# Stick-breaking sums as pairs of fp32r matmuls on a high and a low part, with a 256-column last block

## The reference, cut to the part that the change touches

The program computes two layers of a decoder trunk on 512 positions of width 1024. Each layer has four token mixers side by side (block-sparse attention, a state-space model, a gated delta rule, stick-breaking attention), a gated merge and a feed-forward part. The change touches the stick-breaking mixer alone: four heads of width 64, and for each query t and key k < t a weight sigmoid(z) times the product of (1 - sigmoid) over the keys between k and t. In logarithms that is a reverse sum of softplus(z) over the keys.

## Time and profile before

| | |
|---|---|
| median of the runs | 2020.96 us (2015.9, 2020.96, 2021.32) |
| the profiled execution's own time | 2015.61 us |
| span of that execution (first to last instruction) | 2013.7 us |
| granted TensorE clock, mean | 0.983 |
| PE busy | 1921.9 us, 95% of the span |
| DVE, ACT, POOL busy | 1097.7 (55%), 802.5 (40%), 441.2 us (22%) |
| stick-breaking stage, layer 1 | 340 to 416 us of the span |
| stick-breaking stage, layer 2 | 1336.5 to 1412.5 us of the span |

### The profile page before, as it was taken

The page is one execution under the profiler, slowest core; times in us unless marked ns, Lnnn a source line. Parts: engine busy times, 40 slices in busy tenths (PEclk is TensorE's granted clock), DMA queues, the critical chain, the costliest instruction groups (busy, mean ns, idle before and its releaser), DMA issues.

```text
span 2013.7 us, 26307 instructions
## 1 busy us (share of the span) xinstructions
PE 1921.9 (95%) x10340; PEld 1525.6 (76%) x10340; DVE 1097.7 (55%) x1704; ACT 802.5 (40%) x1256; POOL 441.2 (22%) x254
## 2 busy tenths in 40 slices
PE   7999799999999999999999988999999999999999
PEld 5678687677777888888877777866777788888887
DVE  6955566643485555543359255765343845555422
ACT  5443653643253322222253436445432533223221
POOL 3446222142170000000045271321411800000000
PEclk9999999999999999999999989999998999999999
DMA  5331122121162232232342211221212523232233
GB/s 197 118 116 53 43 71 94 63 77 69 58 240 91 94 98 99 94 108 96 115 168 86 93 48 50 88 94 48 79 63 89 209 84 105 94 102 97 97 103 104
DMA packets 60977, 196.14 MB, mean 97 GB/s; under 512 B 10560, under 2 KB 11072, under 8 KB 58816
## 3 DMA queue, kind: packets, MB, share of 16 engines
q1 hardware_dynamic: 44832, 152.13, 22.9%
q10 hardware_dynamic: 16032, 42.41, 5.6%
HBM read 175.65 MB, written 18.87 MB: 97 GB/s over the span
## 4 chain that ended last, share of the span: by engine, by line
PE 79%; DVE 10%; ACT 4%; POOL 3%; issue 2%; DMA 2%; POOLq 0%; SPq 0%; ACTq 0%; DVEq 0%; PEldq 0%
PE bank L506 22%; PE bank L508 21%; PE bank L507 21%; PE bank L959 2%; PE bank L886 2%; PE bank L1003 2%; DVE arena L2062 1%; DVE wL L1513 1%; DMA raw<-weights 1%; PE bank L895 1%; POOL wL L2134 1%; PE bank L867 1%; DVE arena L1556 1%; PE bank L948 1%; PE bank L876 1%
## 5 line engine op out<-in xcount | busy, mean ns | idle before, releaser
L506 PE MATMUL bank<-hH,wH 128*128 128x512 f32 (+1 forms) x1536 | 617.0, 402 | 22.4 <-DVE hL L1522 9.7
L508 PE MATMUL bank<-hH,wL 128*128 128x512 f32 (+1 forms) x1536 | 604.1, 393 | 0.0
L507 PE MATMUL bank<-hL,wH 128*128 128x512 f32 (+1 forms) x1536 | 603.6, 393 | 0.0
L2134 POOL TENSOR_TENSOR wL<-raw,wH 128x1024 fp32r<-128x1024 f32 (+1 forms) x114 | 275.2, 2419 | 1070.0 <-ACT wH L1107 1069.9
L1107 ACT ACTIVATE wH<-raw 128x1024 fp32r<-128x1024 f32 (+1 forms) x276 | 287.9, 1045 | 258.7 <-PE bank L508 215.9
L506 PEld LDWEIGHTS bank<-hH,wH 128*128 128x128 f32 (+1 forms) x1536 | 290.3, 189 | 101.4 <-issue 26.7
L508 PEld LDWEIGHTS bank<-hH,wL 128*128 128x128 f32 (+1 forms) x1536 | 289.8, 189 | 64.9 <-issue 0.8
L507 PEld LDWEIGHTS bank<-hL,wH 128*128 128x128 f32 (+1 forms) x1536 | 290.6, 189 | 60.9 <-issue 2.1
L1513 DVE TENSOR_TENSOR wL<-raw,wH 128x1024 fp32r<-128x1024 f32 x162 | 214.1, 1321 | 211.7 <-ACT wH L1107 211.0
L506 PE MATMUL bank<-hidH,wH 128*128 128x512 f32 x352 | 139.7, 397 | 0.0
L508 PE MATMUL bank<-hidH,wL 128*128 128x512 f32 x352 | 138.5, 394 | 0.0
(11 more groups left out here) (424 smaller groups left out, 2628.9 us busy)
## 6 DMA issues: line engine op xcount, KB each, us to landing
raw<-weights SPq DMA_DIRECT2D x279, 512.0 KB, 3.7
gates<-gst ACTq DMA_DIRECT2D x64, 256.0 KB, 2.4
gload<-gates ACTq DMA_DIRECT2D x16, 1024.0 KB, 7.4
arena<-weights ACTq DMA_DIRECT2D x10, 512.0 KB, 5.7
xT<-x SPq DMA_DIRECT2D x4, 512.0 KB, 6.8
pj<-weights ACTq DMA_DIRECT2D x4, 512.0 KB, 4.3
out<-xT SPq DMA_DIRECT2D x8, 256.0 KB, 4.2
sbv<-weights ACTq DMA_DIRECT2D x2, 512.0 KB, 5.8
```

Of the source, the lines that this page charges most:

```text
L506: mm(out, a[0], b[0], start=start, stop=False)
L507: mm(out, a[0], b[1], start=False, stop=False)
L508: return mm(out, a[1], b[0], start=False, stop=stop)
L2134: tt_(l, x, h.bitcast(F32), SU).then_inc(slab_taken[i % RING], 1)
```

```diff
+        sums_w = sb("sums_w", [P, 2, P], F32R)
...
+        sbH = sb("sbH", [P, NT, S], F32R, at="arena", skip=4 * 4096)
+        sbL = sb("sbL", [P, NT, S], F32R, at="arena", skip=4 * 6144)
...
                     def sb_sums(n):
                         h, kb = n // 4, 3 - n % 4
-                        pe.wait_ge(*of("sp_masked", n + 1))
+                        pe.wait_ge(*of("sp_low", n + 1))
                         if n >= 2:
                             pe.wait_ge(*of("d_ready", n - 1))
                         out = PS[4 + n % 2]
                         for j in range(kb, NT):
-                            last = mm(out[:, P * (j - kb):S - P * kb], cst("ge") if j == kb else ones,
-                                      sb_sp(h, j)[:, P * j:S], start=(j == kb), stop=(j == NT - 1), skip_group_check=True)
+                            c = P * min(j, 2)
+                            to = out[:, c - P * min(kb, 2):S - P * min(kb, 2)]
+                            w = sums_w[:, 0 if j == kb else 1, :]
+                            mm(to, w, sb_high(j)[:, c:S], start=(j == kb), stop=False, skip_group_check=True)
+                            last = mm(to, w, sb_low(j)[:, c:S], start=False, stop=(j == NT - 1),
+                                      skip_group_check=True)
...
                             act(e, e, ACT.Ln, bias=1.0).then_inc(q["sp_ln"], 1)
+                        for n in now:
+                            a.wait_ge(*of("sp_masked", n + 1))
+                            if h:
+                                a.wait_ge(*of("cum_ps", 4 * h))
+                            kb = 3 - n % 4
+                            act(sb_high(kb)[:, P * kb:S], sb_tile(n)[1], ACT.Copy).then_inc(q["sp_high"], 1)
                         fill(FILL["sb"][h])
...
+                        v.tensor_copy(sums_w[:, 0, :], cst("ge"))
+                        v.tensor_copy(sums_w[:, 1, :], ones)
...
-                            v.wait_ge(*of("sp_ready", n - 3))
+                            v.wait_ge(*of("sp_low", n - 3))
...
-                        stt(sb_sp(h, kb)[:, r], sb_z(h, kb)[:, r], 0.0, sb_e(n)[:, r], ALU.max, A_).then_inc(q["sp_ready"], 1)
+                        stt(sb_e(n)[:, r], sb_z(h, kb)[:, r], 0.0, sb_e(n)[:, r], ALU.max, A_).then_inc(q["sp_ready"], 1)
...
+                    def sb_softplus_low(n):
+                        kb = 3 - n % 4
+                        r = slice(P * kb, S)
+                        v.wait_ge(*of("sp_high", n + 1))
+                        tt_(sb_low(kb)[:, r], sb_e(n)[:, r], sb_high(kb)[:, r].bitcast(F32), SU).then_inc(q["sp_low"], 1)
...
+                        at = P if kb == 3 else 0
+                        stt(z, PS[4 + n % 2][:, at:at + S - P * kb], -1.0, z, M, A_).then_inc(q["d_ready"], 1)
...
+                    for x in (sb_high(3), sb_low(3)):
+                        ts(x[:, 2 * P:3 * P], ones, 0.0, None, M)
...
                                 sb_softplus(n)
                                 sb_softplus_mask(n)
+                                if n % 4:
+                                    sb_softplus_low(n - 1)
+                            sb_softplus_low(4 * h + 3)
```

More of the change, by code:

```diff
@@ L122 @@
              "sbz_ps": 16, "sc_cmp_ps": 2, "sc_ps": 32, "silu_ready": 6, "skk_ps": 4, "skq_ps": 4, "sm_ps": 1,
[L123 to L129, removed]
+             "sm_ready": 1, "sp_exp": 16, "sp_high": 16, "sp_ln": 16, "sp_low": 16, "sp_masked": 16,
+             "sp_ready": 16, "sq_ready": 16, "sq_sum": 8, "sqk_ready": 4, "ss_ps": 2, "st_ready": 17,
+             "su_ps": 4, "t_cos": 3, "t_ps": 12, "t_ready": 11, "t_sin": 4, "tanh_ready": 6, "tr_ps": 4,
+             "tr_taken": 4, "trig_done": 6, "u_chunks": 4, "u_copied": 13, "u_ready": 23, "u_zeroed": 3,
+             "vn_ps": 4, "vn_ready": 4, "vt_ps": 1, "vt_ready": 1, "wexp_ready": 16, "wt_ps": 4, "wt_ready": 4,
+             "x_ready": 2, "xo_ready": 8, "y5_ps": 2, "y5_ready": 2, "y5_sq": 2, "y5_tanh": 4, "y_copied": 11,
+             "y_ps": 14, "y_ready": 12, "z_copied": 16, "z_tanh": 2}
 PK = {}
@@ L286, in program @@
             gy_ready s5_done
-            sbz_ps z_copied nb_ready sp_exp sp_ln sp_ready sp_masked cum_ps d_ready d_masked wexp_ready sbpv_ps sb_done
+            sbz_ps z_copied nb_ready sp_exp sp_ln sp_ready sp_masked sp_high sp_low cum_ps d_ready d_masked wexp_ready sbpv_ps sb_done
             qn_ready rot_ps t_sin t_cos rot_ready kdup_ready vt_ps vt_ready
@@ L420, in sb_z, with sb_high, sb_low @@
             return arena[:, 2048 * (h % 2) + S * kb:2048 * (h % 2) + S * kb + S]
-        def sb_sp(h, kb):
-            return arena[:, 4096 + 2048 * (h % 2) + S * kb:4096 + 2048 * (h % 2) + S * kb + S]
+        def sb_high(kb):
+            return sbH[:, kb, :]
+        def sb_low(kb):
+            return sbL[:, kb, :]
         def sb_e(n):
@@ L1923, in sb_softplus @@
                         v.wait_ge(*of("sp_ln", n + 1))
-                        if h >= 2:
-                            v.wait_ge(*of("cum_ps", 4 * h - 4))
-                        stt(sb_sp(h, kb)[:, r], sb_z(h, kb)[:, r], 0.0, sb_e(n)[:, r], ALU.max, A_).then_inc(q["sp_ready"], 1)
+                        stt(sb_e(n)[:, r], sb_z(h, kb)[:, r], 0.0, sb_e(n)[:, r], ALU.max, A_).then_inc(q["sp_ready"], 1)
                     def sb_softplus_mask(n):
-                        h, kb = n // 4, 3 - n % 4
-                        c = slice(P * kb, P * kb + P)
+                        c = slice(P * (3 - n % 4), P * (3 - n % 4) + P)
                         v.wait_ge(*of("sp_ready", n + 1))
-                        tt_(sb_sp(h, kb)[:, c], sb_sp(h, kb)[:, c], cst("lt"), M).then_inc(q["sp_masked"], 1)
+                        tt_(sb_e(n)[:, c], sb_e(n)[:, c], cst("lt"), M).then_inc(q["sp_masked"], 1)
+                    def sb_softplus_low(n):
[3 more added lines that the diff above has]
+                        tt_(sb_low(kb)[:, r], sb_e(n)[:, r], sb_high(kb)[:, r].bitcast(F32), SU).then_inc(q["sp_low"], 1)
                     def sb_weight(n):
@@ L1937, in sb_weight @@
                         z = sb_z(h, kb)[:, P * kb:S]
-                        stt(z, PS[4 + n % 2][:, 0:S - P * kb], -1.0, z, M, A_).then_inc(q["d_ready"], 1)
+                        at = P if kb == 3 else 0
+                        stt(z, PS[4 + n % 2][:, at:at + S - P * kb], -1.0, z, M, A_).then_inc(q["d_ready"], 1)
                     def sb_weight_mask(n):
```

## The result

The changed kernel takes 2023.72 us (median of 18 runs, 2018.61 to 2028.21), the kernel before, measured beside it, 2015.61 us (18 runs, 2013.56 to 2021.32). The ratio is 1.0039, 95% interval 1.0031 to 1.0048: some 8 us **slower**, just above the 0.3% that can be told from no change. The 2020.96 us of three runs, on which the forecast of 2025.0 stood, was a high median. That the absolute time came out near the forecast is therefore luck; the difference is the thing to explain: 4.0 us were forecast, 8.1 measured.

The account below looks back on a forecast made before the run. PE was taken to bound the kernel, busy 95% of the span. Per layer 1.4 - 0.1 - 0.2 + 0.9 = 2.0 us late, 4.0 for both, gave 2025.0 us on the 2020.96 median; range 2016.0 to 2030.0.

Parts of the forecast that it names:

- The saving of PE: Third and fourth groups of a head's sums take 2.12 us instead of 3.45, 1.33 us less per head.
- The loop's stations: Times within a middle head, counted from its mark (start of the filler tile behind a head's sums); next mark at 15.6 us.
- first head: First score to first mark: 1.4 us late, from added copies, two slab splits, and zero fills taken at 0.3 us.
- second step: First to second mark: 15.6 us, 0.1 less than the 15.74 before, PE's saving being spent in a new wait.
- third step: Second to third mark: 15.6 us, 0.2 less than the 15.84 before.
- last step: Third to fourth mark: 13.5 us, 0.94 late, with DVE's first-weight mask held by POOL's split.
- to the next stage: Last mark to the next stage's first matmul: nothing late behind the values but by the same shift.
- the clock: Rival, chance 0.20: PE's new pauses halve the clock for 6.8 us stretches, 1.7 us in each layer's last head; 2028.4 us.
- the sign of being wrong that the prediction names: Among the listed signs of a wrong forecast: stretches of half the clock in the stage.
- DVE ahead of POOL in the last head: Rival, chance 0.25: DVE's mask starts before POOL's split, last step near 11.3 us, -0.1 us per layer, time 2020.8.
- Weight loads that show: Rival, chance 0.04: full-height matmuls in the sums each cost 0.107 us more, 12 us in all, time 2037.
- The saving arrives: Rival, chance 0.09: the loop loses its 2.2 us wait, PE bounds again, 1.33 us saved for eight heads, 2010.4.

Follow-up runs that it names:

- the run with PE kept busy: Changed kernel plus matmuls whose result nobody reads in PE's waits ahead of the third score and the third and fourth groups of sums: 2017.07 us, ratio 1.0002.
- The run with POOL's part held back: Changed kernel, but POOL starts the slab's low part behind heads 2, 3 and 4 only after DVE masked that head's last weight: 2021.17 us, ratio 1.0025.
- the first four experiments: POOL's part held back 2021.17 us, ACT's split one head later 2010.56, the kernel before with that split 2010.50, changed kernel with PE kept busy 2017.07.
- the run with the early split and PE kept busy: Changed kernel with ACT's slab split moved ahead of the weights' last exponential, one head later, and fewer unread matmuls in PE's waits: 2006.99 us, ratio 0.9957.
- the kernel before with the same split: Kernel before the change, with ACT's slab split moved one head later, ahead of the weights' last exponential: 2010.50 us, ratio 0.9976.

## Why the prediction was right and wrong

**Right: what bounds the stage.** The saving of PE came in full: the third and fourth group take 2.18 us, 2.12 were forecast. It was spent in waiting, as forecast, but in two places: 1.44 us ahead of the third group, which DVE ends, and 0.87 ahead of the third score, where the forecast had one wait of some 2.2 us. The loop's stations behind the mark at 362.62: first softplus 3.54 (forecast 3.62), POOL 9.51 (9.36), last absolute value done 13.41 (13.27), third group 13.76 (13.51).

**Mis-sized: the terms of the sum.** From the run with PE kept busy, against the kernel before:

| term, layer 1 | forecast | measured |
|---|---|---|
| first head | +1.4 | 25.28 - 23.72 = +1.56 |
| second step | -0.1 | 15.94 - 15.74 = +0.20 |
| third step | -0.2 | 16.09 - 15.84 = +0.25 |
| last step | +0.9 | 13.88 - 12.57 = +1.31 |
| to the next stage | 0 | 8.64 - 8.76 = -0.12 |
| sum | +2.0 | +3.2 |

In the middle steps three small things were left out, 0.33 us together: the first low part waits 0.16 us for its copy on ACT (367.61), the third group starts 0.35 and not 0.24 behind the last absolute value, and the groups take 0.06 more. They lie one behind the other with POOL's hold, so each counts. The zero fills took 0.27 us (0.3 forecast). The run with POOL's part held back bears the hold out: there the second step is 0.6 us shorter and the last 2.0.

**Wrong: the clock, left out of the forecast and made a rival at 0.20.** The working says that "in the first three heads the 2.2 us of wait take up a slow tile", and prices a fall at 1.7 us in the last head of each layer. The falls came in the first, third and last head of layer 1 and in the first and second head of layer 2. The longest of each layer, 6.8 us, lies on the first head's sums (in layer 1 on its last scores too). One in layer 2 lies on a front tile. The others lie on third and fourth groups and, in layer 1, on the last tile, all of which stand behind the wait or on the path. Against the run with PE kept busy they made the stage 4.1 and 3.1 us longer. So the step that failed is the one that lets the waits of the first three heads take up the slow work, and with it the clock's cost of nothing in the sum; half the clock in the stage is also the sign of being wrong that the prediction names. The rival was built on a pause of 3.4 us; in the middle heads the clock fell behind waits of 0.9 and some 1.5 us. That the rival's number, 7.4 us more than before, is close to the 8.1 measured is luck too: it has one fall in the last head of each layer, which came in layer 1 alone.

**How it adds up.** In the profiles the order costs 3.2 and 3.4 us and the clock in the stage 4.1 and 3.1, together 13.8 us. The rest of the program is 6.6 us shorter (1854.0 against 1860.6), with 51 us of half clock there in place of 68. The rest varies between profiles by several us either way (1853 to 1861 in ten profiles, its half clock from 51 to 72). Of the 6.6 us, 3.6 lie ahead of the first score of layer 1, which the change does not touch but for two copies; in the ten profiles that score comes at 336.0 to 341.6. So the single profile is no measure of what the change does to the rest.

The runs tell more. Taken from the mean clock (twice what is missing to 1, times the span), the time at half clock in the whole program rose from 72 to 83 us. Among the 18 runs of the changed kernel, a run with 1 us more at half clock took 0.28 us more (a fit through their times and clocks; 0.27 among the 30 runs of the kernel before beside the first four experiments). By this estimate the clock accounts for 3.1 of the 8.1 us and 5.0 are left for the order, of which 4.0 were forecast. The run with PE kept busy doesn't fit as well: it stands 1.6 us above the kernel before, with 66 us at half clock in place of 72, which leaves 3.3 us for the order, where its stages are 6.6 longer. Where the other 3.3 us come back stays open; no run was made for that.

**The other rivals.** DVE ahead of POOL in the last head: fell by 0.04 us (405.67 against 405.71). By the Trainium skill ("SBUF — State Buffer", section "SBUF: two separate sides") whichever of the two starts first keeps the shared ports for its whole instruction; the trace agrees, with the mask held for 2.46 us in both layers. Weight loads that show: fell, 256 columns stand 0.12 us apart (376.80, 376.92). By the Trainium skill ("TensorE: Matmul & The Clock Gate", sections "LDWEIGHTS (loading the stationary operand)" and "The mechanism") a load of 128 columns takes 107 ns and overlaps a running matmul only in other row groups. The estimate worked from that, 107 ns more on each full-height matmul, isn't borne out in this stream: with 256 columns and more hardly any of the load shows. The saving arrives: not in the change as it is, but in part in the run with the early split and PE kept busy (3.5 us below the kernel before with the same split, 10.6 forecast).

## What to carry to other kernels

Work that is taken from the engine that bounds a stage becomes a wait if the other engines' lists need as long; price the new wait twice, as time and as granted clock on what stands behind it. Where an in-order list puts a slab's split ahead of the next step's inputs, look for a pause of both engines that the split can fill (here the one ahead of a table change), and move it there before the saving is judged. A wait that can't be removed may be filled with matmuls that nobody reads, a little shorter than the wait; here that brought 6.7 us. And compare the rest of the program between profiles before a gain or a loss is put down to the stage that was edited.

## What the runs showed of the hardware

- In the changed kernel the clock fell to 0.50 in one middle head of each layer (the third in layer 1, the second in layer 2) behind two waits of PE of 0.9 and some 1.5 us. The other middle head has the same waits and stayed at 1.00. In the profile of the kernel before, with one wait of 0.6 to 0.8 us in such a head and 3.45 us of work in its third and fourth group in place of 2.18, it did not fall in the stage. With the waits filled it stayed at 1.00 behind the first mark, in both layers.
- Two profiles of the same program have their falls in the stage at the same places, within 0.7 us.
- Two fp32r matmuls of 128 columns and one pair of 512 behind them took 1.27 us at half the clock, with 256 columns in place of 128 it was 1.28: the narrow pair saved nothing.
- A DVE instruction with both inputs in SBUF that started 0.04 us behind POOL's part of a split took 2.46 us, in both layers (405.71 and 1408.30), in place of 0.29.
